# A fifth quad in seven products in the key blocks of an mLSTM layer, and an own sum moved one stream earlier

## The diff under test

The quads of a keys two become five instead of four. The order of its 32 steps changes: the first quad stands in steps 0 and 1, where it stood in steps 4 and 5, the last one stays at steps 16 and 17, and the first block ends with step 20 instead of step 19. The second own sum of the gates moves from piece 0 of the keys' stream on VectorE to piece 31 of the gates' stream, and the first own sum of the keys from piece 20 to 21. The order of the weights in memory follows `keys_first`.

```diff
-FEW_V = 4
+FEW_V = 5
...
     lead, steps = list(range(quads, PAIRS)), []
-    steps += [(lead.pop(0), 0) for _ in range(max(2, PAIRS - 3 * quads))]
     for c in range(quads):
         steps += [(c, 0), (c, 1)]
-        steps += [(lead.pop(0), 0) for _ in range(min(2, len(lead)))]
+        if c < quads - 1:
+            steps += [(lead.pop(0), 0) for _ in range(2)]
     return tuple(steps + [(c, 0) for c in lead] + [(c, 1) for c in range(quads, PAIRS)])
...
-OWN_KEYS = 20
+OWN_GATE = 31
+OWN_KEYS = 21
...
                 def gates_at(o, z, y):
-                    return ((0, lambda: own_sums(gates_two(h), 1)), (o, output_gate), (z, silu_gate),
-                            (y, head_output))
+                    return ((o, output_gate), (z, silu_gate), (y, head_output))
...
-                two_pieces = ((SCORES, scores), (SCORES + 1, values_lo), (SCORES + 1, scores_lo),
+                two_pieces = ((SCORES, scores), (OWN_GATE, lambda: own_sums(gates_two(h), 1)), (SCORES + 1, values_lo), (SCORES + 1, scores_lo),
```

## What the kernel has to compute

```python
h = _rmsnorm(x, norm_gain)
proj = h @ w_in                      # 256 x 4096 times 4096 x IN_COLS
(m_q, m_k, m_v, m_o, m_z, ...) = jnp.split(proj, split_points, axis=-1)
qk = silu(_causal_conv(concatenate([m_q, m_k]), w_conv))
h_m = _mlstm(mq, mk, mv, i_pre, f_pre)
h_m = sigmoid(m_o) * h_m
h_m = h_m * rsqrt(mean(h_m * h_m) + RMS_EPS) * mlstm_norm_gain
y_m = h_m * silu(m_z)
...
return _rmsnorm(x + concatenate([y_m, y_a]) @ w_out, final_norm_gain)
```

## Where the time went without the edit

| | before |
|---|---|
| time, median of 3 runs (lowest to highest) | 1738.35 us (1738.0 to 1738.95) |
| the profiled execution: its own time / its span | 1738.52 us / 1736.5 us |
| TensorE busy | 1724.5 us (99%), 7964 matmuls |
| VectorE busy | 1371.8 us (79%) |
| ScalarE busy | 964.7 us (56%) |
| DMA | 354.78 MB, mean 204 GB/s |
| granted clock of TensorE, mean | 0.998 |

### Its profile

The page is one execution under the profiler, slowest core; times in us unless marked ns, Lnnn a source line. Parts: engine busy times, 40 slices in busy tenths (PEclk is TensorE's granted clock), DMA queues, the critical chain, the costliest instruction groups (busy, mean ns, idle before and its releaser), DMA issues.

```text
span 1736.5 us, 22267 instructions
## 1 busy us (share of the span) xinstructions
PE 1724.5 (99%) x7964; PEld 1432.7 (83%) x7964; DVE 1371.8 (79%) x1753; ACT 964.7 (56%) x1344; POOL 20.0 (1%) x33
## 2 busy tenths in 40 slices
PE   9999999999999999999999999999999999999997
PEld 7888888888888888888888888888888888888886
DVE  7547786688877777778887888888888988888876
ACT  7545554555556666655555556555555665465553
POOL 0000000000000000000000000000000000000000
PEclk9999999999999999999999999999999999999999
DMA  9757556565664444456656665666566656665674
GB/s 381 247 173 243 201 203 214 183 206 195 204 219 146 158 157 147 134 171 216 211 177 218 208 217 175 217 214 208 181 217 212 211 185 215 218 221 204 218 269 180
DMA packets 98336, 354.78 MB, mean 204 GB/s; under 512 B 10688, under 2 KB 11200, under 8 KB 97472
## 3 DMA queue, kind: packets, MB, share of 16 engines
q1 hardware_dynamic: 94480, 336.96, 57.0%
q10 hardware_dynamic: 3760, 16.52, 2.7%
HBM read 347.67 MB, written 5.77 MB: 204 GB/s over the span
## 4 chain that ended last, share of the span: by engine, by line
PE 99%; DMA 0%; DVE 0%; ACT 0%; DVEq 0%; POOLq 0%; issue 0%; SPq 0%; POOL 0%; ACTq 0%
PE acc_a L772 13%; PE acc_a L774 13%; PE acc_a L773 13%; PE acc_b L772 12%; PE acc_b L774 12%; PE acc_b L773 12%; PE bank_xy L773 4%; PE bank_xy L774 4%; PE bank_xy L772 4%; PE bank_z L773 2%; PE bank_z L772 2%; PE bank_z L774 2%; PE bank_v L772 2%; PE bank_v L773 2%; PE bank_v L774 2%; PE bank_z L1119 1%
## 5 line engine op out<-in xcount | busy, mean ns | idle before, releaser
L1831 DVE TENSOR_TENSOR w_split<-w_raw,w_split 128x1024 fp32r<-128x1024 f32 x471 | 572.2, 1228 | 202.4 <-ACT w_split L1306 199.1
L1306 ACT ACTIVATE w_split<-w_raw 128x1024 fp32r<-128x1024 f32 x470 | 492.3, 1056 | 323.2 <-PE acc_b L774 148.0
L772 PE MATMUL acc_a<-w_split,lhs_hi 128*128 128x512 f32 x892 | 350.7, 393 | 0.0
L774 PE MATMUL acc_a<-w_split,lhs_lo 128*128 128x512 f32 x892 | 347.8, 390 | 0.0
L773 PE MATMUL acc_a<-w_split,lhs_hi 128*128 128x512 f32 x892 | 347.6, 390 | 0.0
L772 PE MATMUL acc_b<-w_split,lhs_hi 128*128 128x512 f32 x814 | 320.2, 393 | 0.0
L774 PE MATMUL acc_b<-w_split,lhs_lo 128*128 128x512 f32 x814 | 317.2, 390 | 0.0
L773 PE MATMUL acc_b<-w_split,lhs_hi 128*128 128x512 f32 x814 | 316.9, 389 | 0.0
L774 PEld LDWEIGHTS acc_a<-w_split,lhs_lo 128*128 128x128 f32 x892 | 167.4, 188 | 35.6
L772 PEld LDWEIGHTS acc_a<-w_split,lhs_hi 128*128 128x128 f32 x892 | 167.5, 188 | 32.0 <-DVE w_split L1831 0.7
L773 PEld LDWEIGHTS acc_a<-w_split,lhs_hi 128*128 128x128 f32 x892 | 167.7, 188 | 30.8
(11 more groups left out here) (513 smaller groups left out, 2371.3 us busy)
## 6 DMA issues: line engine op xcount, KB each, us to landing
w_raw<-in_w_all SPq DMA_DIRECT2D x614, 512.0 KB
m_s_lo<-s_lo_kept ACTq DMA_DIRECT2D x4, 1536.0 KB, 7.8
wide<-in_x SPq DMA_DIRECT2D x8, 512.0 KB, 10.2
xres<-in_x ACTq DMA_DIRECT2D x8, 512.0 KB, 5.2
out_y<-wide SPq DMA_DIRECT2D x8, 512.0 KB, 3.6
gained_x<-in_x_cols_first SPq DMA_DIRECT2D x6, 512.0 KB, 8.1
toe<-in_toe_bias ACTq DMA_DIRECT2D x4, 512.0 KB, 6.5
gain_f<-in_final_norm_gain ACTq DMA_DIRECT2D x1, 2048.0 KB, 8.8
```

Of the source, the lines that this page charges most:

```text
L772: pe.matmul(dst, a[0], b[0], start=start, stop=False)
L774: return pe.matmul(dst, a[1], b[0], start=False, stop=stop)
L1306: act.activation(w_hi[:, cols], w_raw[:, cols], ACT.Copy).then_inc(hi_done, 1)
L1831: dve.tensor_tensor(w_lo[:, cols], w_raw[:, cols], w_hi[:, cols].bitcast(F32), ALU.subtract).then_inc(lo_done, 1)
```

## Forecast, written ahead of the run

TensorE was taken to bound the kernel. Waits of 2.6 us a head, 7.8 for three, less 2.04 saved, made it 5.8 us slower: 1744.0 us expected, range 1737.0 to 1748.5.

## Timing with the edit

Run time stayed within half a per cent, up by 0.25%.

The changed kernel takes 1742.82 us (median of 16 runs, 1741.63 to 1744.08) against 1738.32 us before (16 runs, 1737.71 to 1739.85). The ratio is 1.0025, 95% interval 1.0018 to 1.0033: slower by 0.25%, 4.5 us between the medians. The profiled execution after took 1741.94 us, one of the shorter ones, 3.4 us over the profiled one of before.

The account below looks back on a forecast made before the run.

Parts of the forecast that it names:

- The saving of 2.04 us: TensorE, keys of three heads: one more quad each saves nine passes of 0.227 us, 2.04 us or 0.12%.
- The wait of 0.5 us for the shared banks at the keys' start: TensorE, keys' first step: gates' last shared sums end near 869.5, banks wanted at 869.17; some 0.5 us a head.
- Another 0.4 us for the second own sum: Gates' second own sum on VectorE, behind one more own sum and one weight remainder: another 0.4 us wait a head.
- 1.4 us more further on: Step 10: second quad's preparation begins 1.6 us later, TensorE reaches it only 0.2 later; about 1.4 us waiting a head.
- 0.3 us a head for the later own sum of the keys: Keys' own sum, now two steps ahead of the transposes instead of three: about 0.3 us more waiting a head.
- The strongest way to the other side: TensorE's slack in the alternating stretch absorbs delays, only saved passes remain: 1736.3 us; chance of landing within 0.2%: 0.29.

## Afterwards

### Why the prediction was right

The forecast was 1744.0 us and the measured time is 1742.8 us, slower as forecast. The main cause is the place of the first quad on VectorE: its preparation, some 7 us, now stands between the gates' shared sums, VectorE comes out of it late, and TensorE, which had hardly waited in this stretch, waits 5.7 us more over the three heads, against 2.0 us of saved passes. Four quads in the same new place took 1744.8 us, 6.5 us over the kernel before: the place makes the loss, without a fifth quad.

- **The saving of 2.04 us**, nine passes of 0.227 us for one more quad in each of three heads: right. In the new order five quads took 2.0 us less than four.
- **The wait of 0.5 us for the shared banks at the keys' start**: right in mechanism (the gates' shared sums, behind the first quad's preparation, free TensorE's bank late), 0.30 us in two heads and 0.55 in the other. VectorE had finished the sums at 868.9 us, not 869.5, and TensorE was ready 0.4 us earlier too.
- **Another 0.4 us for the second own sum**: 0.34 us in each head. In the trace this sum of the gates' second block follows the late shared sums without a pause on VectorE. That it was moved to the gates' stream is not the cause: moved alone, with the old order, it left the time at 1738.0 us, against 1738.4 without the move.
- **1.4 us more further on, since the chain of work on VectorE up to the weight remainder of step 10 had no slack**: 0.32 us in the third quad and 0.89 at step 10, 1.2 together. The delay came out smaller too: the second quad's preparation began 0.8 us later than the first one's before, not 1.6, and TensorE reached that quad 0.3 us earlier, not 0.2 later. With the gate product on VectorE ahead of that step cut to a thirty-second, the wait of 0.89 us vanished in all three heads and the kernel took 1740.05 us, 2.8 less. That this chain had no slack could be read before: the remainder ended at 894.9 us and its step began at 895.0.
- **0.3 us a head for the later own sum of the keys**, which the transposes of the keys need: this term was wrong, it came to nothing. In the changed kernel the transposes follow the last product after the usual 0.23 us. VectorE had the own sum done at 928.2 us, and ScalarE's scaling of it ended at about 929.7 us, just ahead of the transposes at 929.96:

```profile
928.40 1.32 ACT L1668 ACTIVATE stage<-stage,rstd 128x512 f32<-128x512 f32 x2
```

```profile
929.96 0.60 PE L815 MATMUL bank_v<-c,stage 128*128 128x128 f32 x4
```

  With five quads two steps later and the gate pieces set earlier, where the sums come later too, the same place did wait, 0.68 us a head.
- **The strongest way to the other side**, that slack takes up the delay in the stretch where quads and ordinary steps alternate, which would have given 1736.3 us: it did not. VectorE was busy 94% of the window from 871 to 881 us before, and the 0.80 us by which the second quad's preparation began late stood undiminished at the remainder of step 10.

The waits came to 7.8 us over three heads in the forecast and to 5.7 us in the trace, 2.1 us less; the time is only 1.2 us below the forecast, since the trace does not show all of the loss: by its spans the loss is 3.6 us, by the medians 4.5 us. So part of the closeness is luck: the waits were forecast too long, and 0.9 us came from outside the sum. Runs of the changed kernel lie between 1741.6 and 1744.1 us, and in the trace of the kernel with the cut product VectorE waited 1.1 us for the first quad's weights in one head; that late weights make up the rest is only argued.

### What to carry to other kernels

Saved work on the engine that sets the end is worth its time only if the engine that feeds it has room just there: here 2.0 us were saved on TensorE and 5.7 us of waiting added. Look at the busy share of the feeder in the stretch where the new work lands, and at the smallest distance between the end of its chain and the step that needs it, not at its average (VectorE was busy 79% on average, with a distance of 0.1 us at step 10). When work is brought forward in a program that runs in order, list what now stands behind it and who waits for that. And when an order is shifted, move the small pieces with it: the five quads set two steps later took 1749.8 us with the gate pieces left in place and 1740.05 us with them set one place earlier.

### What the runs showed of the hardware

With five quads set two steps later and the gate pieces left in place (1749.8 us), TensorE waited 2.2 us at step 8 of each head, and after this wait its clock fell, in the first and the third head. In the first, it started again at 893.43. The windows (stretch, length, busy by engine, granted clock, DMA share) right after the wait and behind that:

```profile
893.40:894.90 1.50, 1.47 (x6) 1.23 (x7) 1.50 (x2) 0.62 (x1) 0.00 (x0) 1.00 0.22 38
894.90:898.30 3.40, 3.40 (x9) 2.63 (x9) 3.37 (x4) 1.48 (x2) 0.00 (x0) 0.51 0.85 278
```

TensorE came back at full clock, 2.4 GHz, ran six passes, and only then fell to half, 1.2 GHz (a granted 0.51), though it had no gap any more; passes of 512 columns then started 0.43 us apart instead of 0.227. About 1.6 us more went in each of these two heads, on top of the wait. The second head had the same wait, 2.2 us, and kept its clock (a granted 1.00 in both windows behind it). Behind the waits of 0.9 us and less in the changed kernel, and of 1.6 us in the one with the cut product, the passes were soon 0.227 us apart again.

The Trainium skill ("TensorE: Matmul & The Clock Gate", section "Wait — 56ns, not 53.3ns?") gives 426.7 ns from start to start for 512 columns at 1.2 GHz and 215.7 ns at 2.4 GHz. The trace agrees at the lower clock (0.43 us); at the higher one it shows 0.227 us here, 11 ns more, with a weight load for every pass.
